# A decoder layer: the decays' small products are put between the halves of a projection unit, and one conditioning part is summed later

## The diff under test

Two of the three groups of small products move behind a half of the first fv unit each. VectorE copies the cumulative sums after it has scaled q and k instead of before. VectorE's last sum of conditioning part 1 (`add_rows(1, 6)`) moves from before the chunk pairs to behind level 1 of the first solution. TensorE's sum over partitions moves from between the halves of z unit 1 to between the halves of gates unit 0, and the transposes of its result follow that unit. The wait for that result to be taken moves behind the first product of level 1.

```diff
                 S("cum_rows_ps"), 1)
+            project("fv", 0, (0,))
             for t in range(TT):
                 mm(bank(2, 288 + 8 * t, 8), em("cum_chunk"), g8[:, t, :], True, True)
...
             mm(bank(2, 328, 8), km("ones"), g8[:, 0, :], False, True).then_inc(S("cums_ps"), 1)
+            project("fv", 0, (1,))
             pe.wait_ge(S("cum_rows_split"), 1)
...
-            project("fv", 0)
             project("fv", 1)
 
             pe.wait_ge(S("unit_qk"), 2)
-            pe.wait_ge(S("qk_ss_taken"), 1)
+            pe.wait_ge(S("cums_taken"), 1)
...
-            project("z", 1, (0,))
-            pe.wait_ge(S("rowF_taken"), 1)
-            ada_over_rows(1, 5)
-            project("z", 1, (1,))
+            project("z", 1)
...
             project("gates", 0, (0,))
+            pe.wait_ge(S("rowF_taken"), 1)
+            ada_over_rows(1, 5)
+            project("gates", 0, (1,))
             mod_transposes(1, 6)
-            project("gates", 0, (1,))
-            pe.wait_ge(S("mod_cols_taken"), 2)
-            pe.wait_ge(S("attn_ready"), 1)
...
                 if s > 1:
                     pe.wait_ge(S("X_ready"), s - 1)
+                else:
+                    pe.wait_ge(S("mod_cols_taken"), 2)
+                    pe.wait_ge(S("attn_ready"), 1)
...
-            dve.wait_ge(S("cums_ps"), 1)
-            ins = CP(cums.rearrange("p a t h -> p (a t h)"), bank(2, 288, 48))
-            ins.then_inc(S("cums_taken"), 1)
-            dve.wait_ge(S("cums_taken"), 1)
-
             for half in range(2):
                 dve.wait_ge(S("qk_rstd"), half + 1)
...
+            dve.wait_ge(S("cums_ps"), 1)
+            ins = CP(cums.rearrange("p a t h -> p (a t h)"), bank(2, 288, 48))
+            ins.then_inc(S("cums_taken"), 1)
+            dve.wait_ge(S("cums_taken"), 1)
             dve.wait_ge(S("unit_qk"), 2)
...
             last.then_inc(S("tok_taken"), 1)
-            add_rows(1, 6)
             dve.wait_ge(S("pairs_ps"), 1)
...
             level(1).then_inc(S("M_ready"), 1)
+            add_rows(1, 6)
             dve.wait_ge(S("pairs_ps"), 2)
```

## The computation

```python
mod = (c @ w_ada + b_ada).reshape(B, 6, D)        # kernel: 3 parts of 8 row blocks each
h = rms_norm(x, g_norm1) * (1.0 + sc1) + sh1
proj = h @ w_in                                   # dn q,k,v | z | b,a | fox q,k,v | f | gates
g = -exp(a_log) * softplus(dn_a + dt_bias)        # DeltaNet's log decay
gc = cumsum(g, within chunks of 64)               # decays
L = where(strict, (k * beta) @ k.T * exp(gc_i - gc_j), 0)
T = inverse(L + I)                                # kernel: 6 doubling levels, 0 is "the first solution"
log_f = log_sigmoid(fx_f + b_fgate); F = cumsum(log_f)   # FoX's bias
...
x = x + gt1 * (merged @ w_out)
x = x + gt2 * moe_ffn(rms_norm(x) * (1.0 + sc2) + sh2)
```

## The kernel as it stood

| what | value |
|---|---|
| time, median of 3 runs | 1197.88 us (1195.3 to 1198.77) |
| span of the profiled execution | 1197.5 us |
| TensorE matmuls busy | 1113.5 us, 93% |
| VectorE busy | 385.5 us, 32% |
| ScalarE busy | 208.2 us, 17% |
| GpSimd busy | 143.5 us, 12% |
| DMA over 90 to 120 us, 120 to 150 us | 117, 332 GB/s |
| DMA from 330 us on | about 430 GB/s |
| one half of a `split_hi`, one half of a `split_lo` (mean) | 1053 ns, 2702 ns |

### Its profile

The page is one execution under the profiler, slowest core; times in us unless marked ns, Lnnn a source line. Parts: engine busy times, 40 slices in busy tenths (PEclk is TensorE's granted clock), DMA queues, the critical chain, the costliest instruction groups (busy, mean ns, idle before and its releaser), DMA issues.

```text
span 1197.5 us, 15191 instructions
## 1 busy us (share of the span) xinstructions
PE 1113.5 (93%) x6341; PEld 579.6 (48%) x6341; DVE 385.5 (32%) x702; ACT 208.2 (17%) x351; POOL 143.5 (12%) x61
## 2 busy tenths in 40 slices
PE   5999999999999999999898989899999999999896
PEld 2899999996343343333333334343433433333332
DVE  1678977283212221212121212212121322122103
ACT  2466455434000010000000000000000100000002
POOL 0776646900000000000000000000000000000000
PEclk9998999999999999999999999999999999999999
DMA  9983947789999999999999999999999999999996
GB/s 348 356 299 117 332 151 237 240 342 402 401 431 433 430 430 432 429 431 431 430 431 428 433 429 432 430 429 433 429 429 432 429 434 430 429 431 430 425 428 250
DMA packets 58901, 464.73 MB, mean 388 GB/s; under 512 B 7119, under 2 KB 34120, under 8 KB 37614
## 3 DMA queue, kind: packets, MB, share of 16 engines
q1 hardware_dynamic: 58028, 462.91, 93.6%
q10 hardware_dynamic: 786, 1.14, 0.3%
q0 software_dynamic: 48, 0.13, 0.0%
HBM read 463.13 MB, written 1.05 MB: 388 GB/s over the span
## 4 chain that ended last, share of the span: by engine, by line
PE 68%; DMA 25%; DVE 2%; issue 2%; ACT 2%; ACTq 0%; SPq 0%; DVEq 0%
PE ps L530 66%; DMA ring<-in_w_down_dram 17%; DMA kept<-in_w_down_dram 4%; DMA ring<-in_w_gate_up_dram 3%; PE ps L1033 1%; ACT kept L1425 1%; DMA ring<-in_w_in_dram 1%; DMA ring<-in_g_onorm_dram 1%; DVE ring L1645 0%; PE ps L1065 0%; DVE ring L1530 0%; PE ps L538 0%; DVE ring L1659 0%; DVE ring L1639 0%; ACT ring L1173 0%
## 5 line engine op out<-in xcount | busy, mean ns | idle before, releaser
L530 PE MATMUL ps<-ring,kept 128*64 128x512 f32 (+2 forms) x2944 | 642.4, 596 | 30.1 <-DMA ring<-in_w_down_dram 19.4
L530 PEld LDWEIGHTS ps<-ring,kept 128*64 128x64 f32 (+2 forms) x2944 | 209.9, 137 | 437.0 <-issue 396.7
L530 PE MATMUL ps<-kept 128*128 128x128 f32 (+5 forms) x936 | 193.2, 430 | 8.4 <-ACT kept L1425 3.3
L530 PEld LDWEIGHTS ps<-kept 128*128 128x128 f32 (+2 forms) x936 | 105.1, 179 | 98.5 <-issue 85.0
L1421 ACT ACTIVATE kept<-kept 128x512 f32<-128x512 f32 x32 | 20.1, 630 | 724.9 <-DVE kept L1886 724.9
L1985 POOL TENSOR_TENSOR w_lo<-ring,w_hi 128x1024 fp32r<-128x1024 f32 x50 | 133.9, 2702 | 96.0 <-ACT w_hi L1202 95.8
L1886 DVE TENSOR_SCALAR kept<-ps 128x512 f32<-128x512 f32 x32 | 22.1, 692 | 377.0 <-PE ps L530 377.0
L1908 DVE TENSOR_TENSOR kept<-ps,kept 64x512 f32<-64x512 f32 x64 | 44.1, 689 | 298.7 <-PE ps L530 297.7
L530 PE MATMUL ps<-hT_hi,w_hi 128*128 128x256 f32 x304 | 88.4, 291 | 0.0
L530 PE MATMUL ps<-hT_lo,w_hi 128*128 128x256 f32 x304 | 85.9, 283 | 0.0
L530 PE MATMUL ps<-hT_hi,w_lo 128*128 128x256 f32 x304 | 85.9, 283 | 0.0
(11 more groups left out here) (261 smaller groups left out, 719.5 us busy)
## 6 DMA issues: line engine op xcount, KB each, us to landing
ring<-in_w_gate_up_dram SPq DMA_DIRECT2D x52, 4096.0 KB, 28.0
ring<-in_w_down_dram SPq DMA_DIRECT2D x47, 2048.0 KB, 23.4
ring<-in_w_gate_up_dram SPq DMA_DIRECT2D x23, 2048.0 KB, 14.2
kept<-in_w_down_dram SPq DMA_DIRECT2D x16, 2048.0 KB, 24.8
ring<-in_w_ada_dram SPq DMA_DIRECT2D x24, 1024.0 KB, 8.5
ring<-in_w_in_dram SPq DMA_DIRECT2D x22, 1024.0 KB, 9.0
ring<-in_w_out_dram SPq DMA_DIRECT2D x4, 1024.0 KB, 6.9
ring<-in_w_o_fox_dram SPq DMA_DIRECT2D x2, 1024.0 KB, 7.5
```

Source lines behind the costliest of these rows:

```text
L530: return pe.matmul(dst, lhsT, rhs, start=start, stop=stop, skip_group_check=True)
```

## Expected

The prediction took TensorE as nearly always busy where the change acts, VectorE just behind. It set 2 to 7 us lost against 2.7 us won, about +1 us: 1199 us, range 1194.5 to 1203.5.

## Timing with the edit

Change in run time: +0.38%.

The changed kernel takes 1202.51 us (median of 5 runs, 1201.66 to 1204.01) against 1197.88 us (median of 5 runs beside it, 1195.3 to 1198.77): 1.0038 times the time of the kernel before, 95% interval 1.0027 to 1.0049. It is slower by 4.6 us. The profiled execution of the changed kernel is the longest of its five, with a span of 1202.2 us against 1197.5 us.

The account below looks back on a forecast made before the run.

Parts of the forecast that it names:

- 2 to 7 us lost: First solution to TensorE's level 1: 12 to 17 us behind the moved sum, against 9.9 us before.
- The won 2.7 us: TensorE behind the small products: its 6.7 us lower-speed stretch should no longer occur, winning 2.7 us; two chances in three.
- The first solution then comes up to 2.7 us earlier.: Behind the small products: without the lower speed, the pairs and the first solution come up to 2.7 us earlier.
- The load chain: After the first solution: level 1 1.3, sum 2.4 to 3.6, gates unit 1 load 5, splits 2.1, copies about 1.2 us.
- may run slowly again: TensorE behind its wait for level 1: once idle, it may drop to the lower speed again; no size given.
- The other side: Strongest way to faster: load lands in about 4 us, speed holds, 2.7 us and a 0.3 us wait gained: 1195 us; faster 0.2.

Follow-up runs that it names:

- second part of the change: Against the kernel before, only the conditioning moves (block 6's sum, TensorE's partition sum and transposes), small products in one run as before: 1203.37 us, ratio 1.0040.
- first part alone: Against the kernel before, only small products between halves of fv unit 0 and the later copy of the sums, conditioning as before: 1200.68 us, ratio 1.0006.

## Review

### Why the prediction was near, and where its steps failed

The measured time is 1202.51 us, 1.0038 times that of the kernel before, inside the range of 1194.5 to 1203.5 us. The forecast of about 1 us more was too small: it was 4.6 us, 0.38%, and so the outcome was "slower", which had a chance of 0.32, and not "within 0.3%", which had 0.48. The sum did not follow from its own terms: the middle of 2 to 7 us lost, less the whole 2.7 us won, is +1.8 us, and with the gain at its two chances in three +2.7 us. The range held in part by luck: had the 6.05 us by which the first stage ended later reached the end whole, the time would have been about 1203.9 us, above the range.

**Main cause.** The loss comes with the second part of the change: alone it takes 1.0040 times the time of the kernel before (interval 1.0024 to 1.0055), while the first part alone takes 1.0006 times (0.9992 to 1.0019). In the changed kernel the block sum behind level 1 ends at 139.0 us, the load of gates unit 1 that waits for it lands 6.9 us later, ScalarE stands 12.1 us before that load and only then copies the first solution, and TensorE starts level 1 at 148.99 us instead of 145.70. Then its clock is at half (granted clock 0.50 from 150 to 155 us), which makes 3.3 us late into 6.05. With both last block sums one place earlier, and everything else as changed, TensorE starts level 1 at 143.33 us without a wait (counted from the first small products, 0.9 us earlier than the kernel before and 4.4 us earlier than the changed one) and the kernel takes 0.9986 times the time (0.9974 to 0.9997). So with TensorE's new order, which takes the partition sum behind the first solution, the places of the block sums and the loads that hang on them decide whether the kernel loses.

**What is not settled.** It is not the load alone, nor the line of VectorE alone. With the load freed by another order of loads the kernel stayed at 1.0047, because TensorE's partition sum then waited 2.89 us for the block sum itself. With only VectorE's sum put back before the pairs it stayed at 1.0041: VectorE had the first solution at 136.71 us instead of 135.44, and TensorE, which used to do its 1.92 us partition sum ahead of the first solution, now stood 4.98 us and did it afterwards. Against the first part alone, at 1.0006, that kernel has only TensorE's order and its waits changed, so the order has its share in the loss. The old order with the early sums was not run, so the gain of the early sums and the cost of the order are not told apart there. The kernel with the early sums moved two sums and with them the loads of gates units 0 and 1, so it does not tell how much each of the four brings either.

**The won 2.7 us.** The prediction counted all that TensorE's slow stretch behind the small products cost, 2.7 us by its length of 6.7 us, as won, with two chances in three. The step that failed: it read the length of that stretch from one execution and took the order of the products for its cause. In the changed kernel TensorE was still at the lower level for 3.4 us, and with the second part alone, where the three groups stand in one run, also for 3.4 us. Over eight profiled executions of the kernels of this study it lasted 6.7 or 3.4 us with the groups in one run and 3.4 or 0 us with the groups apart, so these executions put no length down to the order. The key transposes came 1.57 us earlier in the profiled execution, of which nothing shows in the time of the first part alone.

**"The first solution then comes up to 2.7 us earlier."** It came 0.13 us earlier. The 1.57 us were given back in the solution itself: VectorE's two subtractions from the identity took 3.35 us instead of 1.29 while GpSimd split gates unit 0 (128.94 to 134.28 us). The two products before them were beside a split in both kernels and took 3.50 us instead of 4.12, so 1.44 us are lost in the two steps together. The same shows with the load freed: VectorE's level 1 took 5.55 us beside GpSimd's split and 1.29 us without it. The Trainium skill, "SBUF — State Buffer", section "Who interferes with whom", says that a VectorE instruction with two SBUF inputs contends with a GpSimd instruction that reads SBUF, and that the lock on what they share is exclusive, so that by the order of issue one of them waits. The trace of the kernel with the load freed agrees: the products and the split each have two inputs in SBUF, and the two products, the first of which began 0.6 us behind the split, ended 0.55 us behind its end (141.26 and 140.71 us).

**The load chain.** The mechanism was right: sum, load, splits, copies, level 1, in this order. The sizes: sum 2.35 us (said 2.4 to 3.6), load 6.9 us (said 5, an estimate that no row or run shows; the median in the row beside it was 9.0), splits 2.0, copies 1.1. From the first solution to level 1 it took 13.55 us, where 12 to 17 us were said, and 10.13 us before (said 9.9). The loss of 3.4 us lies inside the 2 to 7 us.

**The idle TensorE that "may run slowly again".** It was named, but no size stood in the sum. It measured 2.76 us: the 40 products from level 1 on took 7.53 us instead of 4.77. With 20 dense products put into the wait they took 4.77 us again, so the wait of 2.84 us is the cause of the lower level there; the wait of 2.30 us earlier in the same kernel was not followed by it. That kernel was still at 1.0036 (1.0024 to 1.0048), so it is not shown that the end of the kernel gets these 2.76 us back.

**From the first stage to the end.** The sum took a shift in the first stage for a shift of the end. In the profiled executions 6.05 us at the last level became 4.95 us at the landing of the last expert weights and 4.7 us at the end; with the early sums 2.4 us earlier at level 1 became 4.5 us earlier at that landing.

**The other side.** The way to 1195 us needed a load that lands in about 4 us. It took 6.9 us, and the load was not the only thing on the way: freed from the sum, the kernel still took 1.0047 times the time.

### What to carry to other kernels

Before moving a piece of work to a later place, follow who waits for its result besides its reader: here a ring slot and so a load, by it a split, and by the order of one engine's program a copy that the critical engine needed. A gain that hangs on the clock should be read from several executions before it enters a sum; here a stretch of 6.7 us in one profile was 3.4 or 0 us in others. Work that one engine does for another belongs where it is ready before the wait: with the same new order of TensorE the kernel took 0.4% more with the late sum and 0.1% less with early ones.

### What was not expected of the hardware

The same pair of VectorE products, 128x512 with both inputs in SBUF, took 1.29 us alone and, in the kernel with the load freed, 5.55 us beside GpSimd's split, more than four times as long, while the split itself (two halves) took 5.63 us against 4.76 us for another unit in the same trace. And in kernels that change no engine's program ahead of it, the first group of small products started between 98.02 and 100.94 us in the profiled executions; differences of that size ahead of the change are as large as most of the terms in the sum.
